# Output projections taken in halves and in turns, a reordered first mixer, and an eighth weight buffer

## The edit

- The first mixer's order becomes `ga0`, `ga1`, `bl0`, `bl1`, with the turn of the retention's output inside `bl0`; the mean that `o_norm` needs is made during `lg0`, `lg1`.
- `wo0`, `wo1` and `o20`, `o21` are taken in halves of their input: two pieces of the one, two of the other, then the same with the second half (`PAIRED`).
- In the feed-forward part `up5` stands before `dn4`, and `hidden_turn(5)` inside `dn4`.
- In the second mixer the mean for L2139 stands before the last `conv_qk`, one `lo()` moves behind it, `y_turn(1)` stands before `so`'s last piece, and its split before a `lo()` and the last `m_scale`.
- The two pairs of input tiles change roles (`ah`, `al` for `bh`, `bl`) from the retention's branch on.
- An eighth buffer for expert chunks (registers 3 and 9) takes chunk 7 as soon as the logits are made; chunk m from 8 on waits for `s_ch` of m-7. For it `silu`, `HT` and `SW` get other places, `fg` is loaded at the end by SP into register 2, and `block_experts` runs in three rounds of 12 blocks.

```diff
@@ -106,17 +106,21 @@
         ("gr0", (1, 2), (0, 1), "AA"), ("gr1", (1, 2), (3, 4), "AA"),
         ("gb0", (1, 2), (0, 1), "AA"), ("gb1", (1, 2), (3, 4), "AA"),
         ("lg0", (0, 1, 2, 3), (0, 1, 3, 4), "DDDD"), ("lg1", (0, 1, 2, 3), (5, 0, 1, 3), "DDDD"),
-        ("bl0", (1, 2), (0, 4), "DD"), ("bl1", (1, 2), (3, 5), "DD"),
-        ("ga0", (1, 2), (0, 1), "AA"), ("ga1", (1, 2), (3, 4), "AA"),
+        ("ga0", (1, 2), (4, 0), "AA"), ("ga1", (1, 2), (2, 5), "AA"),
+        ("bl0", (1, 2), (0, 1), "DD"), ("bl1", (1, 2), (3, 4), "DD"),
         ("br0", (1, 2), (0, 1), "DD"), ("br1", (1, 2), (3, 4), "DD"),
         ("wo0", (1, 2), (0, 1), "DD"), ("wo1", (1, 2), (3, 4), "DD")]
+
+PAIRED = {"wo0", "o20"}
 COLUMNS = {"lru0", "lru1", "q0", "q1", "k0", "k1", "lg0", "lg1"}
 for _j in range(7):
     if _j < 6:
         PROJ.append((f"g{_j}", (1, 2), (0, 1), "AA"))
+    if _j == 5:
+        PROJ.append((f"up{_j}", (1, 2), (2, 3), "DD"))
     if _j:
         PROJ.append((f"dn{_j - 1}", (1, 2), (), "--"))
-    if _j < 6:
+    if _j < 5:
         PROJ.append((f"up{_j}", (1, 2), (2, 3), "DD"))
 PROJ += [("qk0", (1, 2), (0, 1), "AD"), ("qk1", (1, 2), (3, 4), "AD"),
          ("ug", (1, 2), (0, 1), "AA"), ("vg", (1, 2), (3, 4), "AA"),
...
-            pieces += [(i, k, min(step, kn - k), n) for k in ks]
+            parts.append([(i, k, min(step, kn - k), n) for k in ks])
+        pieces, PIECES = [], [[] for _ in chunks]
+
+        def take(i, qs):
+            for q in qs:
+                PIECES[i].append(len(pieces))
+                pieces.append(parts[i][q])
+
+        for i in range(N0):
+            if NAMES[i] in PAIRED:
+
+                for qs in ((0, 1), (2, 3)):
+                    take(i, qs)
+                    take(i + 1, qs)
...
-        slots = [ra_, NS + 3, NS + 2, rb_, rc_, NS, NS + 1]
+        slots = [ra_, NS + 3, NS + 2, rb_, rc_, NS, NS + 1, NS + 4]
 
         def chunk_slot(m):
-            return slots[m % 7]
+            return slots[m % 8]
 
         def slot_view(s):
             if s < NS:
                 return ring[:, s, :].rearrange("p (j n) -> p j n", j=2)
             if s == NS + 2:
                 return R[:, 1:5:3, 0:2048]
+            if s == NS + 4:
...
@@ -480,17 +504,20 @@
             fixed(5, PAIRS[0])
             fixed(6, PAIRS[0])
 
+            e.wait_ge(s_lg, 1)
+            fixed(7, PAIRS[0])
+
             def experts(NQ):
                 which, used = [None, None], [None, None]
-                for m in range(7, 6 * NQ):
-                    e.wait_ge(s_ch, m - 6)
+                for m in range(8, 6 * NQ):
...
@@ -505,6 +532,9 @@
                     v = w[bass.ds(which[j], 1)].rearrange("a r n -> (a r) n")
                     e.dma_start(whole_run(m), whole_rows(v, m, 8 if m % 6 < 4 else 4), cond=used[j] == 1,
                                 cond_hint=True).then_inc(s_ring[chunk_slot(m)], 16)
+
+                e.wait_ge(s_ch, 6 * (NQ - 2))
+                e.dma_start(fg, io["final_g_2"].rearrange("(a n) -> a n", a=1).partition_broadcast(P)[:, 0, :]).then_inc(s_fg, 16)
                 for i in range(2):
                     e.wait_ge(s_ln, 7 + i)
                     e.dma_start(out[0, i * P:(i + 1) * P, :], X[:, i, :]).then_inc(s_out, 16)
...
@@ -765,23 +794,23 @@
                     columns(name, q, UA)
                     if name == "lg0" and q == 0:
                         values(7)
+            all_pieces("ga0", UA, True)
+
+            e.wait_ge(s_hd, 8)
+            all_pieces("ga1", UA, True)
             banks_free(NAMES.index("bl0"))
             for q, c in enumerate(pieces_of("bl0")):
                 e.wait_ge(s_zl, 2 * q + 2)
                 piece("bl0", c, UB, False)
-            all_pieces("bl1", UB, False)
-            banks_free(NAMES.index("ga0"))
-            for q, c in enumerate(pieces_of("ga0")):
-                piece("ga0", c, UA, True)
                 if q == 1:
                     e.wait_ge(s_og, 4)
 
-                    e.wait_ge(*OUT["bl1", 2])
+                    e.wait_ge(*OUT["ga1", 2])
                     for g in range(4):
                         turn4((2, 5, 6, 7)[g], GR, 2 * g).then_inc(s_gt, 1)
-            all_pieces("ga1", UA, True)
+            all_pieces("bl1", UB, False)
             e.wait_ge(s_gl, 4)
-            all_pieces("br0", UB, False)
+            all_pieces("br0", UA, False)
 
             def m_turn(half):
                 e.wait_ge(s_m, 2 * half + 2)
...
@@ -809,11 +830,20 @@
                 turn4(banks[0], X, j0).then_inc(s_nt, 2)
                 turn4(banks[1], X, j0 + 2).then_inc(s_nt, 2)
 
+            e.wait_ge(s_ml, 2)
+            banks_free(NAMES.index("wo0"))
+            for c in pieces_of("wo0")[:2]:
+                piece("wo0", c, UB, False)
+            m_turn(1)
             banks_free(NAMES.index("wo1"))
-            for q, c in enumerate(pieces_of("wo1")):
-                piece("wo1", c, UA, False)
-                if q == 2:
-                    x_turn("wo0", 0, (2, 5))
+            for c in pieces_of("wo1")[:2]:
+                piece("wo1", c, UB, False)
+            e.wait_ge(s_ml, 4)
+            for c in pieces_of("wo0")[2:]:
+                piece("wo0", c, UB, False)
+            piece("wo1", pieces_of("wo1")[2], UB, False)
+            x_turn("wo0", 0, (2, 5))
+            piece("wo1", pieces_of("wo1")[3], UB, False)
 
 
...
@@ -833,18 +863,26 @@
                     for q, c in enumerate(pieces_of(f"g{j}")):
                         if j == 0:
                             e.wait_ge(s_nl, (12, 12, 14, 16)[q])
-                        piece(f"g{j}", c, UB, False)
+                        piece(f"g{j}", c, UA, False)
                         if j == 0 and q == 0:
                             x_turn("wo1", 4, (6, 7))
-                        if j and q == 1:
+                        if j and q == (0 if j == 5 else 1):
                             hidden_turn(j - 1)
-                else:
-                    hidden_turn(5)
+
...
+                def ups():
+                    if j:
+                        e.wait_ge(s_fl, 2 * j)
+                        e.wait_ge(*OUT[f"up{j - 1}", 2])
+                    for c in pieces_of(f"up{j}"):
+                        piece(f"up{j}", c, UA, False)
+
+                if j == 5:
+                    ups()
                 if j:
                     e.wait_ge(s_fl, 2 * j)
                     cs = pieces_of(f"dn{j - 1}")
@@ -855,6 +893,8 @@
                             for n in range(2):
                                 t = down(q, c, i, n, j == 1 and q == 0, False)
                         t.then_inc(s_mm, 1)
+                        if j == 5 and q == 1:
+                            hidden_turn(5)
                 if j == 6:
 
                     e.wait_ge(s_lo, cs[-1] + 1)
@@ -866,12 +906,8 @@
                                 t.then_inc(s_mm, 1)
                         if n == 0:
                             t.then_inc(s_dn, 1)
-                if j < 6:
...
+                piece("vm", c, UA, False)
                 if q == 2:
                     spatial(0)
                     spatial(1)
                     m_scores(0)
             banks_free(NAMES.index("so"))
             for q, c in enumerate(pieces_of("so")):
-                piece("so", c, UB, False)
+                piece("so", c, UA, False)
                 if q < 3:
                     m_values(q)
                     m_scores(q + 1)
-                else:
+                if q == 2:
+                    y_turn(1)
+                if q == 3:
                     m_values(3)
-                    y_turn(1)
             e.wait_ge(s_yl, 2)
             banks_free(NAMES.index("o20"))
-            for q, c in enumerate(pieces_of("o20")):
-                piece("o20", c, UA, False)
-                if q == 1:
-                    y_turn(0)
-                    e.wait_ge(s_yl, 4)
+            for c in pieces_of("o20")[:2]:
+                piece("o20", c, UB, False)
             banks_free(NAMES.index("o21"))
-            for q, c in enumerate(pieces_of("o21")):
-                piece("o21", c, UA, False)
-                if q == 2:
-                    e.wait_ge(s_yl, 4)
-                    x_turn("o20", 0, (2, 5))
+            piece("o21", pieces_of("o21")[0], UB, False)
+            y_turn(0)
+            piece("o21", pieces_of("o21")[1], UB, False)
+            e.wait_ge(s_yl, 4)
+            for c in pieces_of("o20")[2:]:
+                piece("o20", c, UB, False)
+            piece("o21", pieces_of("o21")[2], UB, False)
+            x_turn("o20", 0, (2, 5))
+            piece("o21", pieces_of("o21")[3], UB, False)
 
 
...
@@ -1917,15 +1953,10 @@
                     z_product(k - 1)
                 if k > 1:
                     z_lo(k - 2)
-
-            for q in range(4):
-                lo()
-                if q == 0:
-                    z_product(7)
-                    z_lo(6)
-                if q == 1:
-                    z_lo(7)
-            o_norm(0)
```

(53 more changed lines are left out.)

227 lines of the change are left out of this document (116 added, 111 removed).

## The computation

```python
# first block
u = rmsnorm(h, mix_norm_w)
q, k, v, g_ret, lru_in, lru_gate, gate_a, gate_b = split(u @ w_in)     # 8 x 1024 columns
y_ret = (silu(g_ret) * o) @ w_branch_ret          # o: chunked retention, normed by head
y_lru = (gelu(lru_gate) * r) @ w_branch_lru       # r: a gated linear recurrence
h = h + (sigmoid(gate_a) * y_ret + sigmoid(gate_b) * y_lru) @ w_out
g, up = split(rmsnorm(h, ffn_norm_w) @ w_ffn_in)  # 2 x 2816 columns
h = h + (silu(g) * up) @ w_ffn_out
# second block
y = concatenate([y_m, y_g])                       # y_m: mLSTM, y_g: gated MLP with a spatial mix
h = h + y @ w_out_2
h = h + moe(rms_norm(h))                          # 32 experts, 2 of them for each token
out = rms_norm(h, final_g)
```

## Baseline

| what | value |
|---|---|
| time, median of 3 runs | 1172.15 us (1172.1 to 1172.71) |
| profiled execution, its own time | 1168.88 us |
| its span, first to last instruction | 1166.8 us |
| mean granted TensorE clock | 0.967 of full speed |
| TensorE matmuls | 1066.4 us busy, 91% of the span |
| VectorE, ScalarE, GpSimd | 516.0, 375.4, 35.9 us busy |
| moved | 302.08 MB, 259 GB/s over the span |

### Profiler output for the unedited kernel

The page is one execution under the profiler, slowest core; times in us unless marked ns, Lnnn a source line. Parts: engine busy times, 40 slices in busy tenths (PEclk is TensorE's granted clock), DMA queues, the critical chain, the costliest instruction groups (busy, mean ns, idle before and its releaser), DMA issues.

```text
span 1166.8 us, 13064 instructions
## 1 busy us (share of the span) xinstructions
PE 1066.4 (91%) x5274; PEld 714.9 (61%) x5274; DVE 516.0 (44%) x838; ACT 375.4 (32%) x528; POOL 35.9 (3%) x44
## 2 busy tenths in 40 slices
PE   7889999989999999998997769998899898999896
PEld 5768977877777888886876555443434343434332
DVE  3926963457555545546396664331313131312112
ACT  4356344544445444444464351101000000000001
POOL 4000000000001000000001000000000000000000
PEclk9989999999999999998899979999999999999998
DMA  9814453444547464444343377999999999999980
GB/s 280 262 46 161 153 169 112 145 144 151 210 145 260 171 214 154 173 149 160 125 144 145 147 305 291 404 430 427 427 427 427 429 425 429 429 425 429 428 370 37
DMA packets 69395, 302.08 MB, mean 259 GB/s; under 512 B 3364, under 2 KB 9820, under 8 KB 54608
## 3 DMA queue, kind: packets, MB, share of 16 engines
q1 hardware_dynamic: 67096, 294.83, 65.1%
q0 software_dynamic: 1936, 6.26, 1.6%
q10 hardware_dynamic: 296, 0.08, 0.0%
HBM read 306.39 MB, written 1.05 MB: 263 GB/s over the span
## 4 chain that ended last, share of the span: by engine, by line
PE 68%; DMA 12%; DVE 11%; ACT 5%; issue 3%; POOL 0%; SPq 0%; POOLq 0%; DVEq 0%; ACTq 0%
PE pb L1098 14%; PE pb L593 11%; PE pb L595 11%; PE pb L594 11%; PE pb L1114 5%; DMA ext<-in_w_up 4%; DVE wl L1655 4%; DMA ring<-in_w_gate 3%; PE pb L1086 2%; ACT wh L1256 2%; PE pb L1064 2%; DMA ext<-in_w_gate 2%; PE pb L590 2%; DMA R<-in_w_gate 2%; PE pb L1135 1%
## 5 line engine op out<-in xcount | busy, mean ns | idle before, releaser
L1655 DVE TENSOR_TENSOR wl<-ring,wh 128x1024 fp32r<-128x1024 f32 x186 | 227.2, 1223 | 238.1 <-ACT wh L1256 237.4
L1256 ACT ACTIVATE wh<-ring 128x1024 fp32r<-128x1024 f32 x186 | 196.5, 1058 | 258.6 <-PE pb L595 214.1
L1098 PE MATMUL pb<-ring,R 128*64 128x512 f32 x384 | 149.6, 623 | 16.9 <-issue 4.6
L593 PE MATMUL pb<-wl,bh 128*128 128x512 f32 (+2 forms) x368 | 141.1, 383 | 9.2 <-DVE wl L1655 3.7
L595 PE MATMUL pb<-wh,bh 128*128 128x512 f32 (+2 forms) x368 | 139.0, 378 | 0.0
L594 PE MATMUL pb<-wh,bl 128*128 128x512 f32 (+2 forms) x368 | 139.0, 378 | 0.0
L593 PE MATMUL pb<-wl,ah 128*128 128x512 f32 (+1 forms) x296 | 121.6, 411 | 11.8 <-DVE al L2221 7.2
L594 PE MATMUL pb<-wh,al 128*128 128x512 f32 (+1 forms) x296 | 118.2, 399 | 0.0
L595 PE MATMUL pb<-wh,ah 128*128 128x512 f32 (+1 forms) x296 | 118.1, 399 | 0.0
L2440 DVE TENSOR_TENSOR tmpb<-R,pb 128x512 f32<-128x512 f32 x16 | 11.0, 688 | 198.9 <-PE pb L1098 181.1
L1098 PE MATMUL pb<-ext,R 128*64 128x512 f32 x256 | 91.1, 627 | 7.2 <-issue 3.5
(11 more groups left out here) (304 smaller groups left out, 1444.8 us busy)
## 6 DMA issues: line engine op xcount, KB each, us to landing
ring<-in_w_in SPq DMA_DIRECT2D x21, 2048.0 KB
ring<-in_w_gate SPq DMA_DIRECT2D x12, 2048.0 KB
ring<-in_w_down SPq DMA_DIRECT2D x12, 2048.0 KB
ring<-in_w_up SPq DMA_DIRECT2D x12, 2048.0 KB
ring<-in_w_ffn_in SPq DMA_DIRECT2D x10, 2048.0 KB
ext<-in_w_gate SPq DMA_DIRECT2D x8, 2048.0 KB, 18.8
R<-in_w_up SPq DMA_DIRECT2D x8, 2048.0 KB
R<-in_w_down SPq DMA_DIRECT2D x8, 2048.0 KB
```

The source lines that it names most:

```text
L593: e.matmul(o, x[0][:, kk, a:b], l, start=start, stop=False)
L1098: t = e.matmul(psum[b][64 * j:64 * j + 64, :], XG[g % 2][:, kk, off + 64 * j:off + 64 * j + 64], chunk_row(6 * p + 2 * x + j, kk), start=k ...
L1256: e.activation(cut_view(wh, c), ring_piece(c), Copy).then_inc(s_hi, 1)
L1655: e.tensor_tensor(cut_view(wl, c), ring_piece(c), cut_view(wh, c), sub).then_inc(s_lo, 1)
```

## Forecast, written ahead of the run

TensorE was taken to bound the dense part, the weights' stream the expert part, then a fixed tail. 7.8 + 7.9 + 10.2 + 4.9 = 30.8 us off 1172.15 gave 1141.3; range 1137 to 1146, 8 in 10 from 1135 to 1150.

## On the chip

The kernel now needs 2.7% less time.

The changed kernel takes 1141.2 us (median of 4 runs, 1136.59 to 1142.97) against 1172.12 (1171.05 to 1172.71): ratio 0.9731, 95% interval 0.9701 to 0.9762. Predicted were 1141.3 us, 0.9737 of 1172.15, with a range from 1137 to 1146. The two ratios of one kernel lie 0.26% apart, so the 0.2% that the prediction took for what a measurement can tell was too fine. The profiled execution took 1140.23 us, its span 1138.0; by the prediction's sum it should have taken 1138.1. So it gained 28.65 us of the 30.8. The total is close, but not all of its terms are.

What follows compares the result with a forecast made beforehand.

Steps and rivals of the forecast that it cites:

- First mixer, 7.8: First mixer: waits of bl0 and bl1 (5.8 us) and of m_turn(1) (2.0 us) go, together 7.8 us.
- Feed-forward, 7.9: Feed-forward's end: waits of 1.57, 2.86 and 0.93 us and 2.50 us of dn5 at the lower clock go, 7.9 us.
- (a): Second mixer, spatial product's 4.34 us wait for L2139: TensorE starts 2.9 us earlier.
- (b): Second mixer, y_turn(1) earlier: the 4.08 us before o20 become about 0.8; gain 3.3, plus 0.3 at m_values(3).
- (c): Second mixer, o20's first piece at the lower clock, 4.36 us instead of 2.78: 1.6 us gone with the wait.
- (d): Second mixer, y_turn(0) and its splits, 3.17 us idle: input chain about 1.3 too long, gain 1.8 us.
- Eighth buffer, 4.9: Expert part: chunk 7 fills the transfers' hole, every later chunk moves up one place in the stream, gain 4.9 us.
- 1: Rival: waits come back elsewhere in ScalarE's and VectorE's order, 8 to 9 us of dense gain lost, 1150; chance 0.18.
- 2: Rival: the transfers' hole before chunk 8's issue closes because preloads end later, 1144 to 1149; chance 0.05.
- 3: Rival: the eighth buffer does nothing, because the tail or TensorE sets the end, 1146; chance 0.05.
- 4: Rival: the eighth buffer cures more, up to TensorE's 32 us idle, 1114; chance 0.03; milder form 1134 to 1137, 0.10.
- 5: Rival: slower, the new buffer's shorter runs or eight queued loads slow the stream, from 8% all 30.8 us eaten; chance 0.03.

Runs made afterwards that it cites:

- wo_unpaired: Changed kernel with wo0 and wo1 one after the other again, m_turn(1) after one piece: 1142.04 us, ratio 0.9749 to the kernel before.
- ffn_undone: Changed kernel with the feed-forward in the order of before: 1144.51 us, ratio 0.9797 to the kernel before.
- code_hidden: Changed kernel with TensorE making gather(0, 0) and gather(0, 1) ahead of its branch: 1141.53 us, ratio 0.9743 to the kernel before.
- both: Changed kernel, half the gather ahead of TensorE's branch, expert numbers made ahead of VectorE's branch and read early by SP: 1141.57 us, ratio 0.9754 to before.
- slot7: Changed kernel with seven buffers for the experts' chunks, as before: 1144.12 us, ratio 0.977 to the kernel before.
- held: Changed kernel with SP issuing chunks 6 and 7 only after TensorE's first gathers: 1140.91 us, ratio 0.9742 to the kernel before.
- both_seven: The kernel both with seven buffers instead of eight: 1142.61 us, ratio 0.974 to the kernel before.
- after_again: Changed kernel unaltered, a second group of 5 runs: 1143.56 us against 1172.48 for the kernel before, ratio 0.9757.

## Review

### Why the prediction came out as it did

- **First mixer, 7.8**: right, 7.5 us of idle time. The waits of `bl0`, of `bl1` and of `m_turn(1)` are gone, 0.3 us for one `wl` is left; `wo_unpaired` returns the 2.0 alone as 2.08. The 5.8 of the reordered `ga` and `bl` rest on the two traces; they were not undone by themselves.
- **Feed-forward, 7.9**: the waits right (5.36 forecast; 5.0 in `ffn_undone`, since 0.33 stays at `hidden_turn(5)`). The 2.5 of clock: right at its place, where both kernels with the waits show 0.43 us a matmul and none of the twelve without them does. As a term of the end it is not shown: slow stretches elsewhere vary by more. The Trainium skill's rule that the prediction weighed ("TensorE: Matmul & The Clock Gate", section "Loop structure matters more than you think": long waits let the clock fall) agrees with `dn5`; but slow stretches come without a wait at hand, too (below).
- **Second mixer, 10.2**: 11.0 measured, 7.8 idle and 3.2 clock. (a) 1.38 left, forecast 1.5. (b) no wait left before `o20`, forecast 0.8. (c) no slow piece at `o20`; but ten of the thirteen profiles with the new second mixer have a stretch at half clock that begins 1 to 2 us behind `m_values`' wait of 1.62 us. In seven it lasts 3.4 us as here, in `code_hidden`, `both` and `wo_unpaired` twice that, into `so`'s last piece. The prediction's remark that the spatial product's wait cost no slow piece misses the clock of 0.50 from 617.9 to 621.3, right behind it. (d) mis-sized: 2.92, not 1.3 (2.1 in `slot7`, `held` and `ffn_undone`, the three without that slow stretch). The sum from the end of the splits (625.77) gave 9.6 us; it took 12.2 to L2238's end at 637.96, of which 0.9 passed before `o20` began. Missing were 1.67 us of VectorE waiting for `wh` before that `lo()`, and 0.9 of GpSimd's power: "which now hides a `lo()`" is the overlap that was wrong. The power takes 2.54 us with the `lo()` beside it, and 1.64 before, with VectorE idle. Of (a), (b) and (c) none was undone by itself; they rest on the two traces.
- **Eighth buffer, 4.9**: the mis-sized term. All behind the ranks together gained 1.0 us; the buffer alone is worth 3.2 (`slot7`), or 4.1 with both losses cured. Two sentences failed. "I leave them as they are", of the router's idle times: the engines branch there and fetch code, and the loads now lie over it, because TensorE arrives earlier and the loads less so. It costs 2.4 us at chunk 8's issue, and 2.3 with seven buffers. And "SP's issue behind it finds a stream with a chunk still in it": chunk 12 now needs the numbers one product earlier, whose last matmuls end at 701.4, while `block_experts` ends at 702.04 and SP's register loads take 2.7 us more; it costs 1.5 to 1.9 us. 4.9 - 2.4 - 1.5 = 1.0. The first hole did not close: 5 us idle, the 2.5 expected and the 2.4 by which chunk 8 is late. The prediction weighed the Trainium skill's 2.0 us plus bytes over 436 GB/s, 6.8 us a slot. "DMA: Bandwidth & Descriptors", section "Anatomy of one DMA", gives it for transfers that GpSimd issues; these are SP's, and the measured worth is below even one chunk's 4.92.
- **Rivals**: 1 holds at one place, `y_turn(0)` (1.6 us over the forecast); the 2.5 and 1.5 us behind the ranks are another cause, code and the experts' numbers. 2 fell. 3 fell (3.2 to 4.1 us by `slot7` and `both_seven`). 4 and 5 fell: waits for weights up to 2.7 us and 424 to 430 GB/s as before.
- **The sum** hit because 3.1 us more of clock in this one profile stood against 3.9 less behind the ranks. Of the 3.1, 2.85 are at 80 us and at 555 to 580, where the change touches nothing and `after_again` (no slow stretch at 80 us, 10.3 us of it at 552) differs from the same kernel's first profile. The forecast was right in total, and partly by luck.

### What to carry to other kernels

A branch on a value is a transfer too: before loads are laid ahead of it, count the code that must come through the same queues, or put ready work ahead of the branch. When one more buffer lets loads run one step earlier, look at everything a load needs besides the free buffer (here the experts' numbers). Split each stretch of a trace into TensorE's idle and busy time before crediting an edit: waits repeat to hundredths, the clock does not. Work that is "hidden" behind another engine's instruction is free only if it doesn't slow that instruction down.

### What was not expected of the hardware

- Code fetched for a branch waits behind loads queued on the transfer engines: 1.7 us from flag to first code packet with idle transfers, 3.9 to 5.3 with 2 MB loads ahead of it.
- The same 600 matmuls of the second mixer took TensorE 120.1 to 126.1 us in four profiles (the changed kernel twice, `held`, `ffn_undone`; granted clock 0.98 to 0.93), with idle time within 0.4 us of one another.
- The clock falls while TensorE is never idle: the second mixer has a run of 48 matmuls with 8 columns each (567.07 to 574.49 us before, 550.79 to 557.30 after), and in all fourteen profiles the clock falls inside it, for 3.4 to 10.3 us. No run here took these matmuls apart, so that they are the cause is not shown.
- GpSimd's power takes 0.9 us more when it starts beside a running `lo()` of VectorE. Before, with VectorE idle, and after:

```profile
656.09 1.64 POOL L524 TENSOR_TENSOR R<-R 128x8 f32<-128x8 f32 x1 [15.60 <-DVE R L1662]
```

```profile
633.92 1.22 DVE L1693 TENSOR_TENSOR wl<-ring,wh 128x1024 fp32r<-128x1024 f32 x1
634.10 2.54 POOL L554 TENSOR_TENSOR R<-R 128x8 f32<-128x8 f32 x1 [15.93 <-DVE R L1700]
```

The kernel before has the same pair at other shapes: 128 x 16 takes 2.93 us at 259.8 (VectorE idle) and 3.81 at 636.7 (a `lo()` from 636.51 on), 128 x 2 takes 0.70 at 613.7 and 1.60 at 353.2 (a `lo()` from 352.99 on). That the `lo()` causes it rests on these pairs; no run moved it alone.
